# Shifted exponents and later weight splits in the preparation of a chunked recurrence

## The edit

`e1` is written into a buffer whose chunks are 65 columns apart, with a column of ones beside each, so that `e2` is the same buffer read one column over, and the end of a chunk is read in place. The subtraction for `sx`, the exponential for `e2` and the copy into `e_end` go away. The sum `ks` is made in `kd` of the first direction. On VectorE the gate goes behind the first pair of evictions, the first split behind the third pair and the second split behind the fifth. TensorE waits for `bbd` alone before the first Gram product, for `kbd` before the second and for `rbd` before the fourth.

```diff
-        e_end = [at(f"e_end{d}", 72 * K + 480 + 1120 * d, [P, NCH]) for d in range(2)]
+        decay = [at(f"decay{d}", o, [P, NCH, CH + 1]) for d, o in enumerate((49 * K + 4 * N_CONST, B + 129 * K))]
...
+            w["e1"], w["e2"] = decay[d][:, :, 1 - d:CH + 1 - d], decay[d][:, :, d:CH + d]
+            w["end"] = decay[d][:, :, CH * (1 - d):CH * (1 - d) + 1]
...
                 for d, w in enumerate(dirs):
-                    need(act, rw_v, f"sx{d}", p)
-                    rw_a.done(nc.scalar.activation(w["e1"][:], w["s"][:], ACT.Exp, scale=-HALF_DECAY), f"e1{d}")
-                    rw_a.done(nc.scalar.activation(w["e2"][:], w["sx"][:], ACT.Exp, scale=-HALF_DECAY), f"e2{d}")
+                    need(act, rw_v, f"s{d}", p)
+                    rw_a.done(nc.scalar.activation(w["e1"], chunks(w["s"][:]), ACT.Exp, scale=-HALF_DECAY), f"e1{d}")
                     rw_a.done(nc.scalar.activation(w["e3"][:], w["s"][:], ACT.Exp, scale=HALF_DECAY), f"e3{d}")
...
-                    need(v, rw_v, f"s{d}", p)
-                    rw_v.done(nc.vector.tensor_tensor(w["sx"][:], w["s"][:], w["th"][:], ALU.subtract), f"sx{d}")
...
-                    rw_v.done(nc.vector.tensor_tensor(w["abd"][:], chunks(kkn[:, p]), chunks(w["e2"][:]), ALU.mult), f"abd{d}")
+                    rw_v.done(nc.vector.tensor_tensor(w["abd"][:], chunks(kkn[:, p]), w["e2"], ALU.mult), f"abd{d}")
                     rw_v.done(nc.vector.tensor_tensor(w["bbd"][:], chunks(w["bb"][:]), chunks(w["e3"][:]), ALU.mult), f"bbd{d}")
-                    end = CH - 1 if d == 0 else 0
-                    rw_v.done(nc.vector.tensor_copy(e_end[d][:], chunks(w["e1"][:])[:, :, end]), f"end{d}")
-                split_lo(v, pair_tile(p, 0).later(), (0,))
-                dve_pair_gate(v, p, 0)
-                split_lo(v, pair_tile(p, 0).later(), (1,))
...
                 for n, k, dst, mask, sign in (("mt", 0, "mt", up, -1.0), ("kat", 1, "kat", up, 1.0), ("m", 2, "tm", first, -1.0)):
+                    if n == "kat":
+                        dve_pair_gate(v, p, 0)
...
+                split_lo(v, pair_tile(p, 0).later(), (0,))
                 for k, n in enumerate(("brt", "krt")):
...
-                need(v, rw_v, "end1", p)
-                rw_v.done(nc.vector.tensor_tensor(ks[:], dirs[0]["kd"][:], dirs[1]["kd"][:], ALU.add), "ks")
+                split_lo(v, pair_tile(p, 0).later(), (1,))
+                ks = dirs[0]["kd"]
+                rw_v.done(nc.vector.tensor_tensor(ks[:], ks[:], dirs[1]["kd"][:], ALU.add), "ks")
...
                 for d in D2:
-                    need(pe, rw_v, f"end{d}", p)
-                    need(pe, rw_o, f"rbd{d}", p)
+                    need(pe, rw_v, f"bbd{d}", p)
                 both(*[(bank_of(d, 0), 0, w["bbd"], w["abd"], d, f"mt{d}") for d, w in enumerate(dirs)])
+                for d in D2:
+                    need(pe, rw_o, f"kbd{d}", p)
...
                     need(pe, rw_v, f"mt{d}", p)
+                    need(pe, rw_o, f"rbd{d}", p)
```

More of the change, by code:

```diff
@@ L253, in build @@
         base = -(-nc.sbuf_base // 64) * 64
-        slab = 206 * K
+        slab = 206 * K + 64
         ctx.enter_context(nc.sbuf_tensor("slab", [P, slab // 4], F, align_bytes=64))
@@ L920, in build @@
         v_pair = at("v_pair", B + 128 * K, [P, NCH, CH])
[L921 to L924, removed]
+        v_tok = [at("v_tok0", B + 130 * K + 32, [P, NCH, CH]), at("v_tok1", 48 * K + 4 * N_CONST, [P, NCH, CH])]
+        w2t = at("w2t", B + 131 * K + 32, [P, P])
+        a2t = at("a2t", B + 131 * K + 544, [P, P])
         small = B + 60 * K
@@ L929, in build @@
         st = [at(f"st{d}", small + 1024 + 512 * d, [P, 2, CH]) for d in range(2)]
-        e_end = [at(f"e_end{d}", 72 * K + 480 + 1120 * d, [P, NCH]) for d in range(2)]
+        decay = [at(f"decay{d}", o, [P, NCH, CH + 1]) for d, o in enumerate((49 * K + 4 * N_CONST, B + 129 * K))]
+        decay_one = sem("decay_one")
         dirs = []
@@ L939, in build @@
             w["ml"] = {l: at(f"ml{l}_{d}", o + 13 * K + K * l, [P, NCH, CH]) for l in range(1, LEVELS)}
[L941 to L944, removed]
+            for n, k in (("e3", 12), ("th", 13), ("s", 15), ("ad", 17), ("bb", 18), ("kd", 19)):
+                w[n] = at(f"{n}_{d}", o + K * k, [P, T])
+            w["e1"], w["e2"] = decay[d][:, :, 1 - d:CH + 1 - d], decay[d][:, :, d:CH + d]
+            w["end"] = decay[d][:, :, CH * (1 - d):CH * (1 - d) + 1]
             dirs.append(w)
@@ L1006, in build @@
                      + [f"ml{l}_{d}" for l in LV if l > 1 for d in D2])
-        rw_v = Steps(sem("rwkv_dve"), [f"{n}{d}" for d in D2 for n in ("u", "s", "sx")] + [f"{n}{d}" for d in D2 for n in ("ad", "bb", "t", "kd")]
-                     + [f"{n}{d}" for d in D2 for n in ("abd", "bbd", "end")]
+        rw_v = Steps(sem("rwkv_dve"), [f"{n}{d}" for d in D2 for n in ("u", "s")] + [f"{n}{d}" for d in D2 for n in ("ad", "bb", "t", "kd")]
+                     + [f"{n}{d}" for d in D2 for n in ("abd", "bbd")]
                      + [f"{n}{d}" for n in ("mt", "kat", "m", "brt", "krt") for d in D2] + ["ks", "ksr", "q"]
@@ L1015, in build @@
         rw_a = Steps(sem("rwkv_act"), [f"{n}{d}" for d in D2 for n in ("thw", "tha")] + ["vtok0", "vtok1"]
-                     + [f"{n}{d}" for d in D2 for n in ("e1", "e2", "e3")] + [f"btok{d}" for d in D2] + [f"ktok{d}" for d in D2]
+                     + [f"{n}{d}" for d in D2 for n in ("e1", "e3")] + [f"btok{d}" for d in D2] + [f"ktok{d}" for d in D2]
                      + [f"X{l}_{d}" for l in LV for d in D2] + [f"SA{s}_{d}" for s in ST for d in D2])
@@ L1098, in pool_rwkv @@
                     rw_o.done(nc.gpsimd.tensor_tensor(w["kbd"][:], chunks(w["kd"][:]), chunks(w["e3"][:]), ALU.mult), f"kbd{d}")
-                    rw_o.done(nc.gpsimd.tensor_tensor(w["rbd"][:], chunks(rkv[:, p]), chunks(w["e1"][:]), ALU.mult), f"rbd{d}")
+                    rw_o.done(nc.gpsimd.tensor_tensor(w["rbd"][:], chunks(rkv[:, p]), w["e1"], ALU.mult), f"rbd{d}")
                 ident = four(const("istack"))
@@ L1175, in dve_rwkv @@
             nc.vector.memset(tanh_warm[:], 0.0).then_inc(warm_zero, 1)
+            for d in D2:
+                nc.vector.memset(decay[d][:, :, CH * d:CH * d + 1], 1.0).then_inc(decay_one, 1)
+            v.wait_ge(decay_one, 2)
             with v.Fori(0, PAIRS) as p:
@@ L1252, in dve_rwkv @@
                             c = chunk_of(d, s)
-                            rw_v.done(nc.vector.tensor_scalar(st[d][:, now], st[d][:, old], e_end[d][:, c:c + 1], None, ALU.mult), f"G{s}_{d}")
+                            rw_v.done(nc.vector.tensor_scalar(st[d][:, now], st[d][:, old], dirs[d]["end"][:, c], None, ALU.mult), f"G{s}_{d}")
                     for d in D2:
@@ L1260, in dve_rwkv @@
                         if s == 0:
-                            last = nc.vector.tensor_scalar(st[d][:, now], new, e_end[d][:, c:c + 1], None, ALU.mult)
+                            last = nc.vector.tensor_scalar(st[d][:, now], new, dirs[d]["end"][:, c], None, ALU.mult)
                         else:
                             need(v, rw_v, f"G{s}_{d}", p)
-                            last = nc.vector.scalar_tensor_tensor(st[d][:, now], new, e_end[d][:, c:c + 1], st[d][:, now], ALU.mult, ALU.add)
+                            last = nc.vector.scalar_tensor_tensor(st[d][:, now], new, dirs[d]["end"][:, c], st[d][:, now], ALU.mult, ALU.add)
                         rw_v.done(last, f"S{s}_{d}")
```

## The computation

```python
def rwkv7_scan(r, w, k, v, kk, a):
    decay = jnp.exp(-jnp.exp(w))
    b = kk * a
    def step(S, inp):
        r_t, d_t, k_t, v_t, kk_t, b_t = inp
        sa = jnp.einsum('bhij,bhj->bhi', S, -kk_t)
        S = S * d_t[:, :, None, :] + sa[..., None] * b_t[:, :, None, :] + v_t[..., None] * k_t[:, :, None, :]
        return S, jnp.einsum('bhij,bhj->bhi', S, r_t)
    ...

def rwkv7_branch(...):
    ...
    for d in range(N_DIR):
        wd = -jax.nn.softplus(-(w0[d] + jnp.tanh(w_in[d]) @ w2[d])) - 0.5
        ad = jax.nn.sigmoid(a0[d] + a_in[d] @ a2[d])
        kd = k * (1.0 + (ad - 1.0) * k_a)
        ...
        if d == 0:
            y_sum = y_sum + rwkv7_scan(r4, wd4, kd4, v4, kk, ad4)
        else:
            y_sum = y_sum + flip(rwkv7_scan(flip(r4), flip(wd4), flip(kd4), flip(v4), flip(kk), flip(ad4)))
```

## The kernel as it stood

| what | value |
|---|---|
| median of 3 runs | 3610.25 us (3609.06 to 3611.95) |
| the profiled execution | 3610.88 us, span 3609.1 us |
| TensorE matmul busy | 3495.1 us (97%) |
| VectorE busy | 2396.6 us (66%) |
| ScalarE busy | 1635.1 us (45%) |
| GpSimd busy | 352.1 us (10%) |
| chain that ended last | PE 86%, DVE 9%, ACT 3%, issue 2%, POOL 1% |

### Its profile

How to read it: one execution, slowest core, us unless ns; L and a number is a source line. 1 busy time by engine, 2 the same in 40 slices (tenths; PEclk the granted TensorE clock), 3 DMA queues, 4 the chain that set the end, 5 groups by cost and what they waited for, 6 DMA issues and landing times.

```text
span 3609.1 us, 77243 instructions
## 1 busy us (share of the span) xinstructions
PE 3495.1 (97%) x29038; PEld 3257.5 (90%) x29038; DVE 2396.6 (66%) x3379; ACT 1635.1 (45%) x2234; POOL 352.1 (10%) x401
## 2 busy tenths in 40 slices
PE   8999999999999999889999999999999799999997
PEld 8998889899999999889888888889999788888886
DVE  6977767755665477876656565676666665656566
ACT  6456333344444434644444444443444443434344
POOL 5000323200020000212000000020000300000003
PEclk9999999999999999999999999999999899999998
DMA  6444222245655555445555655555554455555564
GB/s 251 158 158 141 84 84 84 72 163 186 202 183 186 186 169 160 145 154 178 185 190 183 194 183 193 183 190 180 169 162 158 131 192 186 187 186 192 183 195 152
DMA packets 165418, 606.16 MB, mean 168 GB/s; under 512 B 18384, under 2 KB 18512, under 8 KB 164992
## 3 DMA queue, kind: packets, MB, share of 16 engines
q1 hardware_dynamic: 164016, 598.25, 51.0%
q10 hardware_dynamic: 1040, 3.16, 0.2%
q0 software_dynamic: 192, 2.23, 0.2%
HBM read 601.47 MB, written 2.10 MB: 167 GB/s over the span
## 4 chain that ended last, share of the span: by engine, by line
PE 86%; DVE 9%; ACT 3%; issue 2%; POOL 1%; DMA 0%; DVEq 0%; ACTq 0%; POOLq 0%
PE bank L332 26%; PE bank L317 14%; PE bank L318 14%; PE bank L319 14%; PE bank L335 13%; PE bank L1291 4%; DVE w_lo L306 3%; ACT w_hi L297 1%; POOL x_norm_acc L426 0%; DVE xa L1903 0%; ACT X L2716 0%; PE bank L1531 0%; DVE nrm_kk L992 0%; DVE xa L1896 0%; DVE ff_s L2133 0%
## 5 line engine op out<-in xcount | busy, mean ns | idle before, releaser
L297 ACT ACTIVATE w_hi<-raw 128x1024 fp32r<-128x1024 f32 x1130 | 1163.2, 1053 | 888.3 <-PE bank L319 516.5
L306 DVE TENSOR_TENSOR w_lo<-raw,w_hi 128x1024 fp32r<-128x1024 f32 x1130 | 1368.4, 1249 | 99.7 <-ACT w_hi L297 99.3
L332 PE MATMUL bank<-hid,w_hi 128*128 128x512 f32 x2048 | 644.8, 396 | 1.4 <-DVE hid L2146 1.2
L317 PE MATMUL bank<-hx,w_hi 128*128 128x256 f32 x1568 | 460.2, 294 | 12.2 <-DVE w_lo L306 12.2
L335 PEld LDWEIGHTS bank<-hid,w_lo 128*128 128x128 f32 x2048 | 385.3, 188 | 90.1
L318 PE MATMUL bank<-hx,w_hi 128*128 128x256 f32 x1568 | 445.9, 284 | 0.0
L319 PE MATMUL bank<-hx,w_lo 128*128 128x256 f32 x1568 | 445.4, 284 | 0.0
L335 PE MATMUL bank<-hid,w_lo 128*128 128x256 f32 x2048 | 402.5, 278 | 0.0
L317 PE MATMUL bank<-u,w_hi 128*128 128x256 f32 (+1 forms) x1280 | 366.9, 287 | 9.5 <-DVE w_lo L306 9.5
L318 PE MATMUL bank<-u,w_hi 128*128 128x256 f32 (+1 forms) x1280 | 368.8, 288 | 0.0
L319 PE MATMUL bank<-u,w_lo 128*128 128x256 f32 (+1 forms) x1280 | 367.4, 287 | 0.0
(11 more groups left out here) (459 smaller groups left out, 6218.7 us busy)
## 6 DMA issues: line engine op xcount, KB each, us to landing
raw<-stream SPq DMA_DIRECT2D x1130, 512.0 KB, 4.1
x_raw<-xT SPq DMA_DIRECT2D x4, 512.0 KB, 7.3
mem_raw<-memT ACTq DMA_DIRECT2D x4, 512.0 KB, 10.1
x_res<-xT POOLq DMA_DIRECT2D x1, 2048.0 KB, 8.6
out<-X SPq DMA_DIRECT2D x4, 512.0 KB, 2.6
cst<-consts SPq DMA_DIRECT2D x1, 1504.0 KB, 13.1
w_sb<-w ACTq DMA_DIRECT2D x1, 384.0 KB, 5.2
a_sb<-a ACTq DMA_DIRECT2D x1, 384.0 KB, 5.3
```

Of the source, the lines that this page charges most:

```text
L297: nc.scalar.activation(w_hi[:, slot], raw[:, slot], ACT.Copy).then_inc(hi_ready, 1)
L306: nc.vector.tensor_tensor(w_lo[:, slot], raw[:, slot], w_hi[:, slot].bitcast(F), ALU.subtract).then_inc(lo_ready, 1)
L317: nc.tensor.matmul(dst, w_hi[:, slot, j], hi, start=first, stop=False)
L332: nc.tensor.matmul(bank[:], w_hi[:, slot, i], moving[:, kt].rearrange("p a t -> p (a t)"), start=kt == 0, stop=False)
```

## Forecast, written ahead of the run

It took TensorE to set the pace of the touched stage. A loss of 3.7 us per pair, 22 us over six, reduced to about 18 us by the first pair's wait and the levels, gave 3628 us, range 3615 to 3636 us.

## On the chip

The kernel now needs 0.99% more time.

The changed kernel took 3645.36 us (median, 3643.86 to 3647.09) against 3609.80 us for the kernel before: a ratio of 1.0099, 95% interval 1.0088 to 1.0110. It is 35.6 us slower, twice the 18 us forecast.

What follows compares the result with a forecast made beforehand.

Steps and rivals of the forecast that it cites:

- the clock: Seven stream steps behind the third Gram product: predicted to begin some 2.3 us later, with no term for a slower clock.
- TensorE sets the pace of this stage: While a head pair's two directions are prepared, TensorE multiplies weight-stream tiles and stops for almost nothing; its exponent-end wait is 5.9 us.
- the smaller preparation: Before the Gram products, two subtractions, two exponentials and two small copies per pair go: at most 5.9 us back, about 5 us.
- the first split would end late: On VectorE behind three pairs of evictions, it ends near 443.7, so TensorE's seven steps begin some 2.3 us later.
- the second split's wait: Behind the next four evictions this split ends near 449.8; TensorE, through near 448.4, waits another 1.4 us.
- the first pair's wait: Before the first pair's Gram products, the longer wait for the exponents' ends is shortened, helping bring 22 us to about 18 us.
- what the levels behind would recover: In the levels after the Gram products, a little of the delay is recovered, helping bring 22 us to about 18 us.
- The forecast's way to end not slower: Slack in the levels behind takes up the whole delay, leaving only the removed wait: 3605 us; chance of faster 0.06.

## Afterwards

### Why the prediction had the direction right and the size wrong

The main cause of the 35.6 us is the place of the two weight splits on VectorE. Behind the evictions they come after the point at which TensorE needs them: TensorE waits in each of the six pairs, 26.0 us in all, and the first wait is followed by a stretch at half its clock. With only the splits and the gate put back in front of the evictions, the kernel took 3604.73 us; with only them moved in the kernel before, it took 3645.08 us.

In terms, from the measured kernels. The third column is a difference of medians, so it is good to a few us. The last two are from one trace of each kernel: the six preparations together, each from a pair's first small product to the first product of its levels, which are the recurrence's products behind the Gram products. They leave out what differs from one execution to the next elsewhere.

| step | time | difference | six preparations | difference |
|---|---|---|---|---|
| kernel before | 3610.49 us | | 150.4 us | |
| shifted exponents, order as before | 3604.73 us | -5.8 us | 144.9 us | -5.5 us |
| and the second split late | 3616.31 us | +11.6 us | 157.0 us | +12.1 us |
| and the first split late, its wait filled with idle multiplications | 3631.49 us | +15.2 us | 172.9 us | +15.9 us |
| and the wait left empty: the change | 3645.36 us | +13.9 us | 183.6 us | +10.7 us |

The preparations grew by 33.2 us, and the whole span of the profiled execution by 33.0 us. In the second pair they begin and end here, before and after the change:

```profile
428.86 0.71 PE L1318 MATMUL bank<-rkv,w2t 64*128 64x256 f32 x4
453.19 1.15 PE L1291 MATMUL bank<-tm,ml 64*64 64x64 f32 x32
...
433.68 0.71 PE L1318 MATMUL bank<-rkv,w2t 64*128 64x256 f32 x4
463.61 1.15 PE L1291 MATMUL bank<-tm,ml 64*64 64x64 f32 x32
```

- The step that failed is a term that the forecast put at nothing: the clock. It let the seven steps of the stream behind the third Gram product take as long after a wait as without one. In the second pair of the changed kernel they took 4.17 us, at a granted clock of 0.54 over most of them, in place of 2.71 us at 1.00. Before it fell, TensorE had stood still for 3.21 us. Filled with 24 multiplications that nobody reads, the same wait left the clock at 1.00 over the whole stage and the kernel 13.9 us faster, 10.7 us of it in the preparations. The Trainium skill, page "TensorE: Matmul & The Clock Gate", section "HAM oscillation — how this bites in real kernels", tells of a kernel that waits for data ahead of every tile and then starts every tile at the half clock; this trace agrees, with 0.54 behind the wait.
- The trace of the kernel before showed such a fall already, in its first pair, whose wait for the ends is the longest of the six. The forecast used the length of that wait and did not look at the clock behind it. As an estimate, half of such a stretch of 3.4 us lost in each of six pairs is some 10 us:

```profile
384.91 0.69 PE L1291 MATMUL bank<-abd,bbd 64*64 64x64 f32 x32 [3.47 <-DVE e_end L1199]
...
385.90:389.30 3.40, 3.40 (x55) 3.28 (x47) 3.33 (x8) 0.00 (x0) 0.32 (x1) 0.51 0.58 173
```

- The prediction said that TensorE sets the pace of this stage and that the smaller preparation could give back about 5 us. That was right: 5.8 us came back with the old order.
- It said that the first split would end late and the stream's seven steps start some 2.3 us later in each pair. The step was right and a little small: they started 2.72 us later in the second pair. The split took 1.64 us in place of the 1.21 us used, beside a GpSimd product that took 1.71 us where the same group took 0.74 us before. With the first wait filled, this lateness is worth 15.2 us, 2.5 us a pair.
- It said 1.4 us a pair, 8.4 us in all, for the second split's wait. The second split alone behind the evictions measured 11.6 us, with a wait of 1.5 us a pair in the trace and a fall of the clock in one pair.
- The forecast summed to 22 us and took off some 4 us for the first pair's wait and for what the levels behind would recover. With the wait filled, so without the clock's fall, the kernel took 21.0 us more than before: the sum was near. The first pair's part of the deduction was right, for its preparation grew by 1.9 us there and by 4.1 us in each other pair. The levels recovered nothing: they took 170.5 us in the six pairs before and 170.7 us in the changed kernel. The forecast's way to end not slower, slack in the levels that takes up the delay, did not come about either. The 3631.49 us lie inside the stated range, and the change itself, with the clock's fall, does not.

The page "SBUF — State Buffer" of the Trainium skill, section "SBUF: two separate sides", says that GpSimd and VectorE share a port and contend on it. The slow split beside the slow GpSimd product (1.64 and 1.71 us) fits that. In the recurrence of the changed kernel all 28 splits that overlap no GpSimd instruction took 1.21 or 1.22 us, and the longer ones all overlap one, but two that do so for over 1.1 us took 1.22 us as well. No run here took the GpSimd product away, so this part is argued and not shown.

### What to carry to other kernels

When an engine's queue is reordered, follow each moved instruction to its consumer, and ask when the consumer asks for it: a split of 1.2 us that was free beside other work cost 15.2 us in six pairs once it stood behind the evictions. When the wait made that way lies on a TensorE that is otherwise dense, look at the granted clock of the stretch behind the wait and add it to the sum: here it cost nearly as much again, 13.9 us. The trace of before may hold a longer wait of the same kind that shows what it costs, as the first pair did here. Where two edits come in one change, time them apart; here one gained 5.8 us and the other lost some 41 us. Where a difference of medians is only a few us, compare the same stretch in the traces too.

### What the runs showed of the hardware that was not expected

In each of the six pairs of the changed kernel a wait of 3.20 or 3.21 us brought the clock's lower level, 0.50 of 2.4 GHz; in the second pair the slow multiplications are spaced 0.21 us in place of 0.12 us, and last until about 452.6. The length of a wait alone did not tell whether the clock falls: with only the second split late, waits of 1.55 or 1.56 us stood in the second to sixth pairs, and a fall came behind the one in the second pair alone (0.50 from 449.20 to 452.60 us). Nor does the fall come at a fixed point of the wait: in the changed kernel it came some 0.9 us before TensorE went on in the third pair, and 0.2 and 1.3 us after it in the second and the first. The length of the slow stretch isn't the same in every pair of one execution. In the third pair of the changed kernel two windows one after the other, over 7.8 us, show 0.56 and 0.55; in the fifth pair only the first is low:

```profile
506.80:510.70 3.90, 2.52 (x12) 2.56 (x13) 1.23 (x1) 0.00 (x0) 3.82 (x5) 0.56 0.38 127
510.70:514.50 3.80, 3.80 (x82) 3.58 (x84) 0.41 (x2) 0.00 (x0) 2.21 (x4) 0.55 0.04 12
...
626.10:630.00 3.90, 2.88 (x13) 2.91 (x14) 0.88 (x1) 0.00 (x0) 3.82 (x5) 0.58 0.42 134
630.00:633.80 3.80, 3.32 (x109) 2.91 (x107) 1.93 (x5) 0.66 (x2) 1.84 (x3) 0.98 0.01 4
```

So the clock's price differs by pair. Against the kernel with the wait filled, the six preparations of the changed kernel are longer by 1.42, 1.50, 2.49, 1.47, 1.34 and 2.50 us, the third and the sixth with the longer slow stretch: 10.7 us, and not the 8.8 us that six times the second pair's 1.46 us would give. The remaining 3 us of the 13.9 us lie in the levels and outside the stage, and no run shows what they are. A multiplication that nobody needs can be worth its place: the 144 added ones made a kernel faster.
